# Sparse attention on two heads at a time, and layer norms in fewer passes, in a one-core decoder layer

## What was changed

A unit of ATT becomes two heads, one branch, one query tile: 32 units. The scores of the two heads are taken from rows 0 to 63 and 64 to 127 of the array, into two adjoining banks; one reduction takes both maxima, one reciprocal both sums; the transposes of both heads go to one pair of banks, which one copy empties; the products with the values follow each unit, not each four. LAG goes from 3 to 2, and the buffers of probabilities from 4 to 8. In the first and second norm, subtracting the mean and multiplying by the gain are one instruction that doesn't wait for the deviation, and scaling and offset another. The third norm takes its mean from the sum that the add accumulates and its squares on ScalarE; VectorE does all four tiles, and GpSimd none.

```diff
-ATT = [(pr, h, br, q) for pr in range(NH // 2) for q in range(TT) for br in range(2) for h in (2 * pr, 2 * pr + 1)]
+ATT = [(pr, q, br) for pr in range(NH // 2) for q in range(TT) for br in range(2)]
...
@@ TensorE
         def att_scores(n):
-            _, h, br, q = ATT[n]
-            if n >= 4:
-                pe.wait_ge(exp_ready, n - 3)
-
-            mm(banks[n % 4][:, 0:(q + 1) * P], nqrT[:, h // 2, q * P:(q + 1) * P],
-               kT[br][:, h // HPG, h % 2, 0:(q + 1) * P], start=True, stop=False)
-            mm(banks[n % 4][:, q * P:(q + 1) * P], ident_b[:, :], causal_b[:, :], start=False, stop=True).then_inc(att_scored, 1)
+
+            pr, q, br = ATT[n]
+            if n >= 2:
+                pe.wait_ge(exp_ready, 2 * n - 2)
+            banks = att_banks[2 * (n % 2):2 * (n % 2) + 2]
+            for i in range(2):
+                rows = slice(ND * i, ND * i + ND)
+                mm(banks[i][:, 0:(q + 1) * P], nqrT[rows, pr, q * P:(q + 1) * P],
+                   kT[br][rows, 2 * pr // HPG, i, 0:(q + 1) * P], start=True, stop=False)
+            for i in range(2):
+                last = mm(banks[i][:, q * P:(q + 1) * P], ident_b[:, :], causal_b[:, :], start=False, stop=True)
+            last.then_inc(att_scored, 1)
 
         def att_T(n):
-            pe.wait_ge(prob_ready, n + 1)
-            transposes(("pt", n), four(prob[n % 4][:, :], range(ATT[n][3] + 1)))
...
+            pe.wait_ge(prob_ready, 2 * n + 2)
+            if n >= 1:
+                pe.wait_ge(pt_copied, n)
+            for i in range(2):
+                for k in range(ATT[n][1] + 1):
+                    last = nc.tensor.transpose(tp[i][:, k * P:(k + 1) * P], prob[(2 * n + i) % 8][:, k * P:(k + 1) * P], ident)
+            last.then_inc(pt_done, 1)
+
+        def att_pv(n):
...
+            pe.wait_ge(pt_copied, n + 1)
...
+            if br == 0:
+                for h, dst in heads:
+                    mm(dst, vcmp[:, h % HPG, g, :], pcT[:, g, cols], start=True, stop=False)
+            for k in range(q + 1):
+                for h, dst in heads:
+                    last = mm(dst, vsw[:, br, k, g * ND:(g + 1) * ND], PT[n % 4][:, h % 2, k * P:(k + 1) * P],
+                              start=False, stop=(br == 1 and k == q))
+            last.then_inc(pv_done_at(n)[0], 1)
+
+        LAG = 2
@@ ScalarE
+                for i in range(2):
+                    u = 2 * n + i
+                    nc.scalar.activation(prob[u % 8][:, cols], att_banks[u % 4][:, cols], ACT.Exp,
+                                         bias=nmax[:, 0, u % 8:u % 8 + 1], accum_out=rsum[:, 0, u % 8:u % 8 + 1])\
+                        .then_inc(exp_ready, 1)
...
+                act.wait_ge(pt_done, m + 1)
+                if m >= 4:
+                    act.wait_ge(*pv_done_at(m - 4))
+                nc.scalar.activation(PT[m % 4][:, :, cols], tp2[:, :, cols], ACT.Copy).then_inc(pt_copied, 1)
...
+            act.wait_ge(mean_ready, t + 1)
+            link(nc.scalar.activation(ysb[t % 2][:, :], xres[:, t, :], ACT.Square, bias=mv[:, t, 0:1], accum_out=mv[:, t, 1:2]))
+            nc.scalar.activation(std[:, t:t + 1], mv[:, t, 1:2], ACT.Sqrt, bias=eps, scale=1.0 / D).then_inc(std_ready, 1)
@@ VectorE, norms one and two
+            mark(V.scalar_tensor_tensor(out=x, in0=x, scalar=mv[:, t, 0:1], in1=lng[:, 0, :], op0=ALU.subtract, op1=ALU.mult))
             dve.wait_ge(std_ready, TT * which + t + 1)
             link(V.reciprocal(rinv[:, 0, t:t + 1], std[:, t:t + 1]))
...
+            V.scalar_tensor_tensor(out=x, in0=x, scalar=rinv[:, 0, t:t + 1], in1=lng[:, 1, :], op0=ALU.mult, op1=ALU.add)\
+                .then_inc(ln_ready, 1)
@@ VectorE, norm three
+        def add_halves(t):
+
+            x = xres[:, t, :]
+            dve.wait_ge(sum_in[t], 32)
+            link(V.scalar_tensor_tensor(out=x, in0=x, scalar=1.0, in1=xadd[:, t, :], op0=ALU.mult, op1=ALU.add,
+                                        accum_out=rsum[:, 0, t:t + 1]))
+            V.tensor_scalar(mv[:, t, 0:1], rsum[:, 0, t:t + 1], -1.0 / D, None, ALU.mult).then_inc(mean_ready, 1)
+            dve.wait_ge(mean_ready, t + 1)
+            V.scalar_tensor_tensor(out=xadd[:, t, :], in0=x, scalar=mv[:, t, 0:1], in1=lng3[:, 0, :], op0=ALU.add, op1=ALU.mult)\
+                .then_inc(centred, 1)
+
+        def scale_rows(t):
+
+            y = xadd[:, t, :]
+            dve.wait_ge(std_ready, 2 * TT + t + 1)
+            link(V.reciprocal(rinv[:, 0, t:t + 1], std[:, t:t + 1]))
+            dve.wait_ge(centred, t + 1)
+            V.scalar_tensor_tensor(out=y, in0=y, scalar=rinv[:, 0, t:t + 1], in1=lng3[:, 1, :], op0=ALU.mult, op1=ALU.add)\
+                .then_inc(fin_ready, 1)
+
+        dve.wait_ge(ln_in[2], 32)
         for t in range(TT):
...
+            add_halves(t)
+            if t >= 1:
+                scale_rows(t - 1)
+        scale_rows(TT - 1)
```

More of the change, by code:

```diff
@@ L187 @@
              + [("pc", t) for t in range(TT)]
-             + [("pt", n) for n in range(len(ATT))]
              + [("x1", t, j) for t in range(TT) for j in range(2)]
@@ L290, in build @@
     vsw = at("vsw", [P, 2, TT, NG * ND], F32, O_C + 12 * KB)
-    PT = [at(f"PT{b}", [P, TT, P], F32, O_E + b * 2 * KB) for b in range(8)]
-    prob = [at(f"prob{b}", [P, T], F32, O_E + (16 + 2 * b) * KB) for b in range(4)]
+    PT = [at(f"PT{b}", [P, 2, T], F32, O_E + b * 4 * KB) for b in range(4)]
+    prob = [at(f"prob{b}", [P, T], F32, O_E + (16 + 2 * b) * KB if b < 4 else O_A + 2 * b * KB) for b in range(8)]
     vcmp = at("vcmp", [P, HPG, NG, ND], F32, O_C + 1536)
@@ L395, in pair @@
     def pair(name):
-        return [ctx.enter_context(nc.psum_tensor(f"{name}{b}", [P, 512], F32)) for b in range(2)]
-    pp, tp, sp_, op = pair("proj"), pair("tran"), pair("score"), pair("outp")
-    att_banks = sp_ + pp
+        banks = ctx.enter_context(nc.psum_tensor(name, [P, 1024], F32))
+        return banks[:, :].rearrange("p (b n) -> p b n", b=2), [banks[:, 512 * b:512 * b + 512] for b in range(2)]
+    (pp2, pp), (tp2, tp), (sp2, sp_), (_, op) = pair("proj"), pair("tran"), pair("score"), pair("outp")
+    att_banks, att_pairs = sp_ + pp, [sp2, pp2]
     x2_dram = nc.dram_tensor("x2_rows", [T, D], F32, kind="Internal").ap()
@@ L428, in build @@
     max_ready, exp_ready, prob_ready = sem("max_ready"), sem("exp_ready"), sem("prob_ready")
+    pt_done, pt_copied = sem("pt_done"), sem("pt_copied")
     var_ready, std_ready = sem("var_ready"), sem("std_ready")
@@ L448, in build @@
     sum_in = [sem(f"sum_in{t}") for t in range(TT)]
-    normed, gained, fin_ready, out_saved = sem("normed"), sem("gained"), sem("fin_ready"), sem("out_saved")
+    mean_ready, centred, fin_ready, out_saved = (sem(n) for n in ("mean_ready", "centred", "fin_ready", "out_saved"))
     def stage_no(c, t):
@@ L501, in chunk_used, with pv_done_at @@
         return proj_done, PROJ.no(*last) + 1
[L503 to L508, removed]
+    def pv_done_at(n):
+        pr, i = divmod(n, 2 * TT)
+        return (outp_done, OUTP.no("nsa", pr) + 1) if i == 2 * TT - 1 else (pv_done, (2 * TT - 1) * pr + i + 1)
     block = ctx.enter_context(nc.Block())
@@ L609, in _ @@
         for t in range(TT):
-            sp.wait_ge(*((gained, t + 1) if t < POOL_TILES else (fin_ready, t - POOL_TILES + 1)))
-            sp.dma_start(out[t * P:(t + 1) * P, :], xres[:, t, :]).then_inc(out_saved, 16)
+            sp.wait_ge(fin_ready, t + 1)
+            sp.dma_start(out[t * P:(t + 1) * P, :], xadd[:, t, :]).then_inc(out_saved, 16)
         sp.wait_ge(out_saved, 16 * TT)
@@ L709, in _ @@
             pool.wait_ge(gathered[b], n_last * 16 + 16 * ((LAST + 3 - b) // 2))
[L711 to L717, removed]
     @block.tensor
@@ L920, in _ @@
         cmp_T(TT - 1)
-        banks, LAG = att_banks, 3
         def att_scores(n):
-            _, h, br, q = ATT[n]
-            if n >= 4:
-                pe.wait_ge(exp_ready, n - 3)
-            mm(banks[n % 4][:, 0:(q + 1) * P], nqrT[:, h // 2, q * P:(q + 1) * P],
-               kT[br][:, h // HPG, h % 2, 0:(q + 1) * P], start=True, stop=False)
-            mm(banks[n % 4][:, q * P:(q + 1) * P], ident_b[:, :], causal_b[:, :], start=False, stop=True).then_inc(att_scored, 1)
-        def att_T(n):
-            pe.wait_ge(prob_ready, n + 1)
-            transposes(("pt", n), four(prob[n % 4][:, :], range(ATT[n][3] + 1)))
@@ L938, in att_pv @@
-        def att_pv(group):
-            pr, q = divmod(group, TT)
-            if q == 0:
-                take("o", OUTP, outp_free, ("nsa", pr))
[L944 to L948, removed]
+            pr, q, br = ATT[n]
+            if n >= 2:
+                pe.wait_ge(exp_ready, 2 * n - 2)
+            banks = att_banks[2 * (n % 2):2 * (n % 2) + 2]
@@ L949, in att_pv @@
+        def att_pv(n):
+            pr, q, br = ATT[n]
+            if n % (2 * TT) == 0:
+                take("o", OUTP, outp_free, ("nsa", pr))
+            pe.wait_ge(pt_copied, n + 1)
             o = op[OUTP.no("nsa", pr) % 2]
```

(68 more changed lines are left out.)

## What the kernel has to compute

```python
def hybrid_layer(...):
    # sparse attention, per head: three branches, each weighted by its own gate
    p_c = softmax(q @ k_cmp.T * scale)                 # compressed keys
    p_s = softmax(q_rot @ k_sel.T * scale, causal)     # "selected" keys: with 8 blocks of 64 and top 16, all of them
    p_w = softmax(q_rot @ k_win.T * scale, causal)     # window of 512: all earlier keys
    o   = g0 * p_c @ v_cmp + g1 * p_s @ v_sel + g2 * p_w @ v_win
    mix = concat([retention, o]) @ w_out
    x = layer_norm(ALPHA * x + mix, ln1_g, ln1_b)
    x = layer_norm(ALPHA * x + cross_attention(x, mem), ln2_g, ln2_b)
    x = layer_norm(ALPHA * x + moe(x), ln3_g, ln3_b)

def layer_norm(x, g, b):
    return (x - x.mean(-1)) * rsqrt(x.var(-1) + 1e-5) * g + b
```

## Baseline

| what | value |
|---|---|
| time, median of 3 (all) | 1326.6 us (1320.86, 1326.6, 2580.26) |
| the profiled execution | 1321.47 us, span 1319.6 us, mean granted clock 0.978 |
| busy: TensorE, VectorE, ScalarE, GpSimd | 92%, 34%, 20%, 12% |
| attention loop, first scores to last product | 282.8 to 379.5 us |
| VectorE maximum of 128 / 512 columns | 288 / 688 ns |
| VectorE reciprocal of one column, in the loop | 154 ns, 64 times |
| ScalarE exponential of 512 columns, then its row sum's read | 689 ns, then 0.19 us |
| ScalarE copy of transposed probabilities, 128 / 512 columns | 274 / 592 ns |
| first add of the third norm, to the end of the span | 1291.0 to 1319.6 us |
| VectorE add, 128x1024, alone | 1.14 us |
| VectorE scale with two scalars, 128x1024 | 0.81 us |

### One profiled run, no edit

How to read it: one execution, slowest core, us unless ns; L and a number is a source line. 1 busy time by engine, 2 the same in 40 slices (tenths; PEclk the granted TensorE clock), 3 DMA queues, 4 the chain that set the end, 5 groups by cost and what they waited for, 6 DMA issues and landing times.

```text
span 1319.6 us, 14320 instructions
## 1 busy us (share of the span) xinstructions
PE 1212.8 (92%) x4800; PEld 618.0 (47%) x4800; DVE 448.8 (34%) x1454; ACT 270.4 (20%) x642; POOL 153.7 (12%) x129
## 2 busy tenths in 40 slices
PE   7999999999999999999999999999898989989860
PEld 3444556776654444544544444444343434334330
DVE  4210433256634101337542333333222222223227
ACT  2111123336530101402201111111111111111110
POOL 1000000000000000000012222212212121212123
PEclk9999999999999999999999999999999999999995
DMA  9211231630000615132389999999999999999924
GB/s 344 80 64 35 64 103 64 224 128 1 2 0 1 233 64 222 62 140 93 139 321 330 334 344 389 386 386 383 399 389 401 389 401 394 400 391 402 337 32 191
DMA packets 72217, 299.02 MB, mean 227 GB/s; under 512 B 10432, under 2 KB 17728, under 8 KB 47456
## 3 DMA queue, kind: packets, MB, share of 16 engines
q1 hardware_dynamic: 55664, 255.09, 48.5%
q0 software_dynamic: 16496, 43.21, 12.2%
HBM read 282.00 MB, written 33.03 MB: 239 GB/s over the span
## 4 chain that ended last, share of the span: by engine, by line
PE 74%; DMA 9%; DVE 7%; issue 4%; ACT 3%; SPq 3%; DVEq 0%; POOLq 0%; ACTq 0%
PE proj L1186 20%; PE proj L767 13%; PE outp L1194 10%; DMA wgu<-in_w_up 5%; PE proj L994 4%; PE proj L1017 4%; PE proj L1061 3%; PE tran L1170 3%; PE proj L870 2%; PE proj L1083 2%; DMA xg<-x_rows,gidx 2%; PE proj L880 2%; SPq L520 2%; PE tran L737 2%; DVE nmax L1805 1%
## 5 line engine op out<-in xcount | busy, mean ns | idle before, releaser
L1186 PE MATMUL proj<-wgu,xgT 128*64 128x512 f32 (+1 forms) x1024 | 340.8, 613 | 30.3 <-issue 25.7
L1186 PEld LDWEIGHTS proj<-wgu,xgT 128*64 128x64 f32 (+1 forms) x1024 | 132.0, 166 | 206.4 <-issue 203.0
L767 PE MATMUL proj<-ring,xT 128*128 128x512 f32 (+1 forms) x448 | 186.6, 572 | 3.7 <-DMA ring<-in_w_in 2.9
L1194 PE MATMUL outp<-wdown,eactT 128*64 128x512 f32 (+1 forms) x512 | 170.2, 596 | 2.1 <-ACT eactT L1562 2.1
L767 PEld LDWEIGHTS proj<-ring,xT 128*128 128x128 f32 x448 | 84.5, 193 | 91.9 <-issue 85.0
L2080 DVE TENSOR_TENSOR eact<-egate,proj 128x256 f32<-128x256 f32 x47 | 19.8, 421 | 255.3 <-ACT egate L1556 255.3
L1194 PEld LDWEIGHTS outp<-wdown,eactT 128*64 128x64 f32 (+1 forms) x512 | 61.3, 162 | 76.5 <-issue 73.6
L651 POOL DMA_INDIRECT xg<-x_rows,gidx x49 | 50.4, 1028 | 369.5 <-DVE snext L1978 188.8
L657 POOL DMA_INDIRECT sum_rows<-ysb,scur x47 | 74.9, 1594 | 153.1 <-DVE ysb L2068 67.0
L1556 ACT ACTIVATE egate<-proj 128x256 f32<-128x256 f32 x47 | 18.1, 384 | 333.5 <-PE proj L1186 333.5
L2068 DVE TENSOR_SCALAR ysb<-outp,wcur 128x512 f32<-128x512 f32 x47 | 35.3, 751 | 120.3 <-PE outp L1194 120.3
(11 more groups left out here) (290 smaller groups left out, 1290.1 us busy)
## 6 DMA issues: line engine op xcount, KB each, us to landing
wgu<-in_w_gate SPq DMA_DIRECT2D x64, 1024.0 KB, 26.0
wgu<-in_w_up SPq DMA_DIRECT2D x64, 1024.0 KB, 31.9
wdown<-in_w_down SPq DMA_DIRECT2D x64, 1024.0 KB, 31.7
ring<-in_w_in SPq DMA_DIRECT2D x5, 2048.0 KB, 16.3
ring<-in_w_xkv SPq DMA_DIRECT2D x4, 2048.0 KB, 7.9
ring<-in_w_out SPq DMA_DIRECT2D x2, 2048.0 KB, 13.7
ring<-in_w_xq SPq DMA_DIRECT2D x2, 2048.0 KB, 12.4
ring<-in_w_xo SPq DMA_DIRECT2D x2, 2048.0 KB, 8.4
```

Of the source, the lines that this page charges most:

```text
L767: last = mm(pp[b][:, 0:W_COLS[c]], xT[:, k, t * P:(t + 1) * P], w[:, k, :], start=(k == 0), stop=(k == KD - 1))
L1186: last = mm(hps[rows, :], xgT[:, k, rows], gu[i % SLOTS][:, :, k, :], start=(k == 0), stop=(k == KD - 1))
L1194: last = mm(yps[m][rows, :], eactT[:, k, rows], wdown[i % SLOTS][:, k, m * 512:(m + 1) * 512], start=(k == 0), stop=(k == 1))
```

## On the chip

The edit saved 0.68% of the run time.

The changed kernel took 1312.65 us (median of 6, 1310.74 to 1316.7) against 1322.34 us for the one before beside it: ratio 0.9932, 95% interval 0.9915 to 0.995. That is 9 us less, where some 20 us were forecast. The ratio and its interval leave out one execution of the kernel before, which took 2580.26 us. The profiled execution took 1312.34 us, against 1321.47 us before.

The account below looks back on a forecast made before the run. The prediction took TensorE to bound the attention loop and VectorE the last norm. About 1324 us less 11 (loop), 1 (second norm) and 8.5 (last norm) gave 1303.5 us, range 1293 to 1313.

Parts of the forecast that it names:

- some 20 us were forecast: Whole kernel: about 1324 us less 11, 1 and 8.5, so 1303.5 us.
- The experts start earlier by as much as was gained ahead of them, and their stage keeps its length: Experts' stage: starts earlier by what the attention loop and second norm give, with its length unchanged.
- three slots in four, 10 us less: Attention scores: only one head's second instruction runs with the next head's first, 10 us less; 20 us if all overlapped.
- The starting sum of 41 us: Attention scores before the change: 320 blocks of 128 columns at 0.128 us, 41 us of TensorE's work.
- The loop gets 11 us shorter: Attention loop, 96.7 us before: 11 us less, range 7 to 18.
- a small net gain: Attention loop: 7 us of waits before the value products partly go; the single pair of transpose banks gives part back.
- 50 forecast: Attention loop: VectorE's busy time drops to some 50 us by fewer fixed costs, about 0.16 us per instruction saved.
- 56 forecast: Attention loop: ScalarE's busy time drops to some 56 us by fewer fixed costs.
- The strongest way to the slower side: Attention's single pair of transpose banks: 1.5 us more stall in each of 32 units, costing 48 us, ending near 1355 us.
- The last norm gives 8 to 9 us: Third norm, 25.6 us on VectorE before: now 4.1 us per tile, 16.6 us and one wait, 8 to 9 us less.
- The second norm gives 1 us: Second norm, ahead of the experts: 1 us less, on its last tile.
- The sum: Whole kernel: about 1324 less 11 (loop), 1 (second norm) and 8.5 (last norm), so 1303.5 us.

## Afterwards

### Why the prediction came out at half of its gain

The main cause: the change gained 16 us where it acts (7.1 us in the attention loop, 9.1 us in the last norm), and lost 7 us in a stage that it doesn't touch. The changed kernel has 80 instructions fewer in VectorE's program ahead of the experts, so VectorE's later loop over the experts lay at another place in that program. With the loop there the experts' stage, in which TensorE waits for a stream of weights, took 608.0 us and not 601.1, and in the same stretch of time the chip loaded instructions in 20 packets and not in 9. With 80 idle instructions in VectorE's program, which put the loop back, the changed kernel took 1305.95 us and not about 1312.6, a ratio of 0.9879 to the kernel before and not 0.9932, and the stage 601.3 us. The unchanged kernel became 6 us slower (1328.16 against 1321.98 us) when its loop was moved to the changed kernel's place plus 256 instructions, and stayed as it was (ratio 0.9998) when its loop was moved by 256 instructions.

That the place of VectorE's loop sets the length of the stage is shown by these runs. That the loads of instructions are what slows the weights is argued: they went together in all ten programs, but no run changed the one without the other.

The Trainium skill, in "Runtime: NRT & Kernel Launch", section "Instruction fetch mechanics", says that each engine's sequencer fetches blocks of 256 instructions over a DMA queue of its own, and that a taken branch whose target is out of its window "forces a DMA fetch of the target page before execution can continue". The runs agree with blocks of 256 as far as they go (a move by 256 instructions changes nothing, one by 176 costs 6 us), but a period of 128 would fit them as well, and the packets seen on queue 14 are of 8192 bytes. Where in the program the boundaries lie, and so why this place brings 20 packets and the other 9, isn't shown. The Trainium skill, in the same section, counts the cost of crossing a block as mostly hidden; here a change of the loop's place cost 6 to 7 us.

Point by point:

- *The experts start earlier by as much as was gained ahead of them, and their stage keeps its length.* This is the step that failed. They did start 7.1 us earlier; their stage became 6.9 us longer. That the gain ahead of them can arrive in full is shown by the run with the loop put back (first matmul at 669.6 us, last group at 1267.29 us against 1274.65 us before), and by the delays: 6.9 us of extra work ahead of the experts cost 7.4 us in the changed kernel.
- *The two heads' scores, on the two row halves of the array, overlap in three slots of four, 10 us less.* The mechanism was right, and the size nearly. On the widest tile the scores of two heads took 1.06 us, from their start to the start of the causal mask's matmuls behind them, where they had taken twice 0.86 us; on tiles of 128 columns next to nothing was gained. Added up in this way over the loop, the scores went from 36 to 25 us, 11 us less. The starting sum of 41 us was too large, since it took 0.51 us per instruction of 512 columns, a duration that overlaps with what follows; from start to start it was 0.43. The Trainium skill, in "TensorE: Matmul & The Clock Gate", section "Part 3: Packing small matmuls — row/col tiling", says that small matmuls placed on separate tiles of the array run at the same time; the 1.06 us agree in part, as full overlap would be 0.86.
- *The loop gets 11 us shorter.* It got 7.1 us shorter, as much as the lower end of the 7 to 18 us given: this term was too large. TensorE's busy time fell by 8.3 us only, less than what the scores gave, as the matmuls of the mask and of the values took some 3 us more from start to start. Its waits, of which the sum expected a small net gain, did not shrink: 7.8 us for ScalarE's copies before the value products became 8.3 us, 10 times, for ScalarE's copies before the transposes. A little of the difference is the clock, granted at 0.98 in this stretch of the trace and at 1.00 before; with VectorE's loop put back it was 1.00, and the projection behind the loop began 7.6 us earlier than before. VectorE was busy 54.5 us (50 forecast) and ScalarE 57.7 us (56 forecast).
- *The strongest way to the slower side was a stall of 1.5 us more in each of 32 units of the attention.* The stalls are there, 1.07 us in the one shown, but only 10 of them, and covered by what the scores gave.
- *The last norm gives 8 to 9 us.* It gave 9.1 us in the trace, from the first add to the end of the span, and the norms alone made the kernel 7 to 8 us faster (1313.62 against 1320.63 us). Two passes of 3.36 and 3.24 us, made while GpSimd worked, became passes of 1.2 to 1.3 us, which is some 4 us of it; the rest is fewer passes. No run parts the two.
- *The second norm gives 1 us.* It gave nothing that shows. In the changed kernel the output projection and the first expert matmul both came 7.1 us earlier; with the norms alone both came 0.4 us earlier.
- *The sum.* Some 20 us were forecast: 11, 1 and 8.5. Measured in the traces it was 7.1, 0 and 9.1, less the 6.9 us of the longer stage, which makes 9.3 us; the span shrank by 9.2.

### What to carry to other kernels

A stage that isn't touched can change its length when the program ahead of it does. When a gain seen in one stage doesn't reach the end, compare the length of every later stage in the two traces and the packets of the instruction queues in them; if these differ, pad the program of one engine at a time by idle instructions where it waits, up to the old place of its loop, before the change is judged. When the work of the busiest engine in a ring is cut, what ends its waits afterwards is to be costed as well: here its waits for another engine's copies stayed at 8 us. And what a row of overlapping matmuls costs is read from start to start, before a saving is worked out from it.

### What the runs showed of the hardware

Ten programs fall into two groups. The stage is counted in the profiled execution, from the first matmul on expert weights to the end of the last; the packets are those of 8192 bytes of DMA queue 14, which loads instructions, between the landings of items 14 and 63 (an item is one expert's weights, the 64 counted from 0, and its landing the arrival of its first two matrices in SBUF); the place is the first instruction of VectorE's loop in the compiled program.

| program | loop at | packets | stage, us | median, us |
|---|---|---|---|---|
| before | 1016 | 9 | 601.1 | 1322.34 |
| norms alone | 1000 | 9 | 600.8 | 1313.62 |
| before, 6.9 us of work added | 1016 | 9 | 604.4 | 1330.22 |
| before, 257 idle instructions | 1272 | 9 | 598.6 | 1321.6 |
| change, loop put back | 1016 | 9 | 601.3 | 1305.95 |
| change | 936 | 20 | 608.0 | 1312.65 |
| attention alone | 952 | 20 | 607.9 | 1321.84 |
| change, 6.9 us of work added | 936 | 20 | 609.4 | 1320.07 |
| change, ScalarE's loop put back | 936 | 19 | 610.7 | 1311.98 |
| before, 177 idle instructions | 1192 | 20 | 607.9 | 1328.16 |

Eleven packets more stand for 5 to 7 us of weight stream, 0.5 to 0.6 us each, though one is in transfer for 0.31 us only. The traces narrow down how the stage gets longer. The DMA engines were not short of work: between 785 and 1251 us their busy share was 1.02 before and 1.01 in the changed kernel, so a pause of VectorE that left the weights' queue empty is not the reason. What changes is the last arrivals. The weights of an item's first two matrices arrive in 32 parts. Counted from the last arrival of item 14, thirty of the parts of item 42 had arrived by 269.9 us in the changed kernel and by 270.1 us before; the last two came at 274.1 and 278.9 us, against 272.4 and 272.5 before. Between the last arrivals of items 21 and 42 the changed kernel had 11 of the packets of instructions, the kernel before one. It is so in the others too: 10 or 11 packets and a last arrival at 278.9 to 281.2 us (attention alone, ScalarE's loop put back, 177 idle instructions), one packet and 272.5 to 273.1 us (257 idle instructions, VectorE's loop put back). For item 63 the 32 arrivals are spread over 21.1 us before, 24.7 us in the changed kernel and 19.8 us with the loop put back.

So at item 42 the last two parts alone are late, and they fall back where the extra packets fall, as it would be if one of the 16 DMA engines carried the loads of instructions and fell back. That the packets lie on that engine isn't shown, as the traces don't name the engine of a packet. Nor is it shown what makes up the part of the 0.5 to 0.6 us that isn't transfer.
